# Block inversion of the recurrent mixer moved from GpSimd to VectorE, in six pieces between the steps of the scan

## What was changed

`invert_blocks` runs on VectorE instead of GpSimd, with the same 60 operations, cut into six pieces that stand in steps 4 to 9 among the operations that were there. The semaphore between stages counts two stages for a pair instead of three. The off-diagonal products (`rw_off`) and their copy move from step 9 to step 2, into PSUM bank 2 instead of bank 4. SyncE issues the loads of w0 and w1 earlier in its list, w0 behind the scaling of B0 and w1 behind that of B1, and without the wait for the tail blocks.

```diff
--- before.py
+++ after.py
@@ -477,6 +477,7 @@
                 plan.add("act", "rw_tk", p, 1, width=2, bank=6)
             if goes_on:
                 plan.add("dve", "rw_lead", n, width=2, bank=4)
+                plan.add("act", "rw_off", n, width=2, bank=2)
         elif i == 3:
             if p >= 0:
                 plan.add("act", "rw_inv", p, 2, width=4, bank=4)
@@ -505,11 +506,8 @@
                 plan.add("dve", "rw_g", n, 2, width=2, bank=6)
             if follows:
                 side(n + 1, "sum_ex", 0, 4)
-        elif i == 9:
-            if follows:
-                side(n + 1, "sum", 1, 6)
-            if goes_on:
-                plan.add("act", "rw_off", n, width=2, bank=4)
+        elif i == 9 and follows:
+            side(n + 1, "sum", 1, 6)
         elif i == 10:
             if follows:
                 side(n + 1, "sum_ex", 1, 4)
@@ -1098,12 +1096,12 @@
             if m < RW_PAIRS:
                 sp.wait_ge(sem("rw_factors"), factored(n, "T1"))
                 load_pair("k", m)
+                sp.wait_ge(sem("rw_scaled"), rw_scaled(n, "B", 0))
+                load_pair("w0", m)
+                sp.wait_ge(sem("rw_scaled"), rw_scaled(n, "B", 1))
+                load_pair("w1", m)
                 sp.wait_ge(sem("rw_bonus_weighed"), n + 1)
                 load_pair("rows", m)
-                full(sp, "rw_tail", n)
-                sp.wait_ge(sem("rw_scaled"), rw_scaled(n, "B", 1))
-                load_pair("w0", m)
-                load_pair("w1", m)
                 load_pair("r", m)
                 sp.wait_ge(sem("rw_scaled"), rw_scaled(n, "T", 0))
                 load_pair("a0", m)
@@ -1425,7 +1423,7 @@
             loaded(pool, "k", p)
             loaded(pool, "rows", p)
             if p >= 1:
-                pool.wait_ge(sem("rw_blocks_stage"), 3 * p - 2)
+                pool.wait_ge(sem("rw_blocks_stage"), 2 * p - 1)
             G.tensor_tensor(kk, RW_IN["k"], across(rw_rows[:, 0, :], NT), ALU.mult).then_inc(sem("rw_keys_weighed"), 1)
 
         def scale_keys(p):
@@ -1441,19 +1439,6 @@
             full(pool, "rw_side", p, "sum_ex", z)
             G.tensor_tensor(RW_IN[f"w{z}"], kk, RW_IN[f"a{z}"], ALU.mult).then_inc(sem("rw_factors"), 1)
             pool.wait_ge(sem("rw_factors"), factored(p, f"B{z}"))
-
-        def invert_blocks(p):
-
-            pool.wait_ge(sem("rw_blocks_stage"), 3 * p + 1)
-            for j in range(1, SUB - 1):
-                shape = [P, j, SUB - 1 - j]
-                rest = Y[:, 0:j, j + 1:SUB]
-                kept = arena[:, kept_at:kept_at + j * (SUB - 1 - j)].rearrange("p (c r) -> p c r", c=j)
-                link(G.tensor_tensor(kept, Y[:, j:j + 1, j + 1:SUB].to_broadcast(shape), Y[:, 0:j, j:j + 1].to_broadcast(shape), ALU.mult))
-                ins = G.tensor_tensor(rest, rest, kept, ALU.subtract)
-                if j + 1 < SUB - 1:
-                    link(ins)
-            ins.then_inc(sem("rw_blocks_stage"), 1)
 
         def factors(p, z):
 
@@ -1512,9 +1497,6 @@
                 scale_values(n)
             if m < RW_PAIRS:
                 weigh_keys(m)
-            if n < RW_PAIRS:
-                invert_blocks(n)
-            if m < RW_PAIRS:
                 scale_keys(m)
             if p >= 1:
                 read_out(p - 1)
@@ -1899,7 +1881,7 @@
         def inverse(p, g):
 
             ps = four_banks(full(act, "rw_inv", p, g), CH)
-            act.wait_ge(sem("rw_blocks_stage"), 3 * p + 3)
+            act.wait_ge(sem("rw_blocks_stage"), 2 * p + 2)
             tiles = inverse_of(p, g).rearrange("p (h j) s -> p h j s", j=RW_TILES)
             for z, solved, to in ((0, G2, slice(0, SUB)), (1, G1, slice(3 * SUB, 4 * SUB))):
                 lead = solved[:, 0:2 * NT, :].rearrange("p (h k) s -> p h k s", h=2)[:, :, RW_TILES * g:RW_TILES * (g + 1), :]
@@ -1967,6 +1949,8 @@
             elif i == 2:
                 if p >= 0:
                     turned_keys(p, 1)
+                if goes_on:
+                    off_blocks(n)
             elif i == 3 and p >= 0:
                 inverse(p, 2)
             elif i == 4:
@@ -1990,11 +1974,8 @@
                     group_values(n, 1)
                 if follows:
                     side(n + 1, "sum_ex", 0)
-            elif i == 9:
-                if follows:
-                    side(n + 1, "sum", 1)
-                if goes_on:
-                    off_blocks(n)
+            elif i == 9 and follows:
+                side(n + 1, "sum", 1)
             elif i == 10:
                 if follows:
                     side(n + 1, "sum_ex", 1)
@@ -2802,11 +2783,21 @@
             taken(dve, "rw_tail", p)
             V.transpose(Y, blocks.rearrange("p s c -> p c s")).then_inc(sem("rw_blocks_stage"), 1)
 
+        def invert_blocks(p, lo, hi):
+
+            if lo == 1:
+                dve.wait_ge(sem("rw_blocks_stage"), 2 * p + 1)
+            for j in range(lo, hi):
+                shape = [P, j, SUB - 1 - j]
+                rest = Y[:, 0:j, j + 1:SUB]
+                kept = arena[:, kept_at:kept_at + j * (SUB - 1 - j)].rearrange("p (c r) -> p c r", c=j)
+                link(V.tensor_tensor(kept, Y[:, j:j + 1, j + 1:SUB].to_broadcast(shape), Y[:, 0:j, j:j + 1].to_broadcast(shape), ALU.mult))
+                link(V.tensor_tensor(rest, rest, kept, ALU.subtract))
+
         def turn_blocks(p):
 
             if p >= 1:
                 taken(dve, "rw_inv", p - 1, 2)
-            dve.wait_ge(sem("rw_blocks_stage"), 3 * p + 2)
             link(V.memset(Y.rearrange("p c r -> p (c r)")[:, 0:SUB * SUB:SUB + 1], -1.0))
             link(V.transpose(G1.rearrange("p s c -> p c s"), Y))
             V.transpose(G2.rearrange("p s r -> p r s"), Y.rearrange("p c r -> p r c")).then_inc(sem("rw_blocks_stage"), 1)
@@ -2877,15 +2868,19 @@
                 mask_tail(n)
             elif i == 4 and goes_on:
                 sum_bonus(n)
+                invert_blocks(n, 1, 7)
             elif i == 5:
                 if goes_on:
+                    invert_blocks(n, 7, 12)
                     mask_g(n, 0)
                 if p >= 1 or follows:
                     sum_squares(p)
             elif i == 6 and goes_on:
+                invert_blocks(n, 12, 15)
                 mask_g(n, 1)
                 mask_rb(n, 1)
             elif i == 7 and goes_on:
+                invert_blocks(n, 15, 20)
                 mask_rb(n, 2)
             elif i == 8:
                 if p >= 1:
@@ -2893,7 +2888,10 @@
                 if follows:
                     key_scales(m)
                 if goes_on:
+                    invert_blocks(n, 20, 25)
                     mask_g(n, 2)
+            elif i == 9 and goes_on:
+                invert_blocks(n, 25, 31)
             elif i == 10:
                 if goes_on:
                     turn_blocks(n)
@@ -3579,7 +3577,7 @@
         def join(p, g):
 
             ps = four_banks(open_("rw_x", p, g), SUB)
-            pe.wait_ge(sem("rw_blocks_stage"), 3 * p + 3)
+            pe.wait_ge(sem("rw_blocks_stage"), 2 * p + 2)
             taken(pe, "rw_off", p)
             for j in range(RW_TILES):
                 for hd in range(2):
@@ -3751,6 +3749,7 @@
                         taken(pe, "rw_side", n, "B", z)
                         taken(pe, "rw_side", n, "K", z)
                     blocks_of(n, "rw_lead", True)
+                    blocks_of(n, "rw_off", True)
             elif i == 3:
                 if p >= 0:
                     inverse(p, 2)
@@ -3779,11 +3778,8 @@
                     g_products(n, 2)
                 if follows:
                     side(n + 1, "sum_ex", 0)
-            elif i == 9:
-                if follows:
-                    side(n + 1, "sum", 1)
-                if goes_on:
-                    blocks_of(n, "rw_off", True)
+            elif i == 9 and follows:
+                side(n + 1, "sum", 1)
             elif i == 10:
                 if follows:
                     side(n + 1, "sum_ex", 1)
```

## The computation

```python
def _rwkv_step(S, inp):
    r, w, kk, kka, kt, v = inp
    sk = jnp.einsum('bhij,bhj->bhi', S, kk)
    S = S * w[:, :, None, :] - sk[..., None] * kka[:, :, None, :] + v[..., None] * kt[:, :, None, :]
    return S, jnp.einsum('bhij,bhj->bhi', S, r)

def _rwkv_scan(S0, seqs, reverse):
    xs = tuple(jnp.swapaxes(t, 0, 1) for t in seqs)
    S, y = lax.scan(_rwkv_step, S0, xs, reverse=reverse)
    return S, jnp.swapaxes(y, 0, 1)

...
        kk = heads(k * k_k.astype(f32))
        kk = kk / jnp.maximum(jnp.linalg.norm(kk, axis=-1, keepdims=True), 1e-12)
        kt = heads(k)[None] * (1 + (a - 1) * heads(k_a.astype(f32)))
...
        S_f, y_f = _rwkv_scan(S0[0], (r, w[0], kk, kk * a[0], kt[0], v), False)
        S_b, y_b = _rwkv_scan(S0[1], (r, w[1], kk, kk * a[1], kt[1], v), True)
```

## The kernel as it stood

| | before |
|---|---|
| median of 3 runs | 4390.8 us (4381.14 to 4395.94) |
| the profiled execution | 4390.8 us, span 4389.5 us |
| mean granted clock of TensorE | 0.933 of full speed |
| busy, whole span: PE / DVE / ACT / POOL | 90% / 32% / 24% / 29% |
| first round (p = -1, no scan), 3119 to 3201 us | 82.00 us, POOL busy 59.91 us |
| one round of the scan (p = 3), 3441.6 to 3523.2 us | 81.60 us |
| busy in that round: PE / DVE / ACT / POOL | 56.89 / 44.48 / 31.90 / 65.24 us |
| granted clock in that round | 0.80 |
| last round (p = 7, no inversion), 3687 to 3781 us | 94.00 us |

### One profiled run, no edit

One profiled execution on the slowest core, in us unless ns is written; L12 is line 12 of the kernel. 1 busy time (PEld: TensorE's weight loads), 2 busy tenths in 40 slices (PEclk: granted clock), 3 DMA queues, 4 the chain that ended last, 5 costly groups with the idle time before them and its releaser, 6 DMA issues. The chain is left out here.

```text
span 4389.5 us, 76765 instructions
## 1 busy us (share of the span) xinstructions
PE 3930.2 (90%) x32827; PEld 2474.1 (56%) x32827; DVE 1421.1 (32%) x2784; ACT 1038.8 (24%) x2228; POOL 1294.4 (29%) x1294
## 2 busy tenths in 40 slices
PE   8989999998999799999699999999476776879999
PEld 7977877877888444564233333444365565434443
DVE  4333332233234221363200112404354554232223
ACT  2032111102200322462211221203243333131111
POOL 4324322423444201210111110013777877110000
PEclk9999999999999899999799999999787777889999
DMA  4244221222222312452799998325111110259999
GB/s 161 83 169 146 77 77 58 96 82 92 77 96 77 91 39 55 139 164 72 274 348 345 345 350 334 124 96 151 66 51 32 42 51 18 99 227 408 408 405 367
DMA packets 277199, 701.28 MB, mean 160 GB/s; under 512 B 27488, under 2 KB 78080, under 8 KB 276608
## 3 DMA queue, kind: packets, MB, share of 16 engines
q1 hardware_dynamic: 250608, 637.58, 39.4%
q0 software_dynamic: 26256, 58.79, 5.0%
HBM read 654.61 MB, written 38.93 MB: 158 GB/s over the span
## 5 line engine op out<-in xcount | busy, mean ns | idle before, releaser
L2966 PE MATMUL banks<-ring,arena 128*128 128x512 f32 x1248 | 541.9, 594 | 0.4 <-DVE arena L2512 0.4
L3007 PE MATMUL banks<-arena 128*128 128x256 f32 x2256 | 506.0, 380 | 3.2 <-DVE arena L2067 2.4
L3399 PE MATMUL banks<-ring,arena 128*64 128x512 f32 x2048 | 473.8, 601 | 13.2 <-DMA ring<-in_moe_w 8.0
L3007 PEld LDWEIGHTS banks<-arena 128*128 128x128 f32 x2256 | 435.0, 199 | 58.4 <-issue 3.1
L2966 PEld LDWEIGHTS banks<-ring,arena 128*128 128x128 f32 x1248 | 235.8, 191 | 288.7 <-issue 286.0
L3007 PE MATMUL banks<-ring,arena 128*128 128x256 f32 x1584 | 356.4, 383 | 1.9 <-DVE arena L2376 1.6
L3007 PEld LDWEIGHTS banks<-ring,arena 128*128 128x128 f32 x1584 | 314.6, 216 | 36.4 <-DVE arena L2376 2.4
L3399 PEld LDWEIGHTS banks<-ring,arena 128*64 128x64 f32 x2048 | 140.6, 137 | 328.1 <-issue 322.1
L1262 POOL TENSOR_TENSOR arena<-ring 128x1024 f32<-128x1024 f32 x47 | 117.2, 2493 | 637.9 <-PE banks L3007 621.6
L3007 PE MATMUL banks<-arena,ring 128*128 128x256 f32 x1280 | 283.0, 379 | 1.2 <-ACT arena L1649 0.7
L3425 PE MATMUL banks<-ring,arena 128*64 128x512 f32 x1024 | 260.7, 661 | 6.9 <-ACT arena L1818 6.9
(11 more groups left out here) (458 smaller groups left out, 5765.6 us busy)
## 6 DMA issues: line engine op xcount, KB each, us to landing
ring<-in_moe_w SPq DMA_DIRECT2D x768, 512.0 KB, 9.0
ring<-in_w_in SPq DMA_DIRECT2D x21, 2048.0 KB, 7.8
ring<-in_ada_w SPq DMA_DIRECT2D x12, 2048.0 KB, 8.1
ring<-in_ada_w SPq DMA_DIRECT2D x24, 1024.0 KB, 5.4
ring<-in_w_up SPq DMA_DIRECT2D x8, 2048.0 KB, 8.1
ring<-in_w_down SPq DMA_DIRECT2D x8, 2048.0 KB, 7.9
ring<-in_na_w_qkv SPq DMA_DIRECT2D x6, 2048.0 KB, 7.9
ring<-in_w_in SPq DMA_DIRECT2D x8, 1024.0 KB, 6.5
```

The source lines that it names most:

```text
L2966: ins = mm(ps[:, 0:ncol], lhs(k), rhs(k), start=(k == 0 and first), stop=(k == nk - 1))
L3007: ins = mm(ps[:, HW * j:HW * (j + 1)], lhs[:, k, j, :] if len(lhs.shape) == 4 else lhs[:, k, P * j:P * (j + 1)], rhs[:, k, :], start=(star ...
L3399: ins = mm(ps, x_chosen[:, b, k, 0:CAP_L], w[x][:, n * W:(n + 1) * W], start=(k == 0), stop=(k == KD - 1))
```

## Expected

The prediction took GpSimd's inversion, with read_out behind it, to close the round's loop. Roughly 1.5 us a round plus 1.5 from faster TensorE gave 21 us over seven rounds; with 9 from the first, 30 us: 4361 us, range 4325 to 4400.

## Timing with the edit

The edit cost 0.7% of the run time.

| | before | after |
|---|---|---|
| median | 4390.8 us (4381.14 to 4395.94) | 4422.78 us (4414.95 to 4424.09) |
| ratio, 95% interval | | 1.007 (1.0054 to 1.0088) |
| span of the profiled execution | 4389.5 us | 4418.7 us |
| busy DVE / POOL over the span | 1421.1 / 1294.4 us | 1602.6 / 1051.3 us |

The change made the kernel 0.7% slower, about 31 us.

What follows compares the result with a forecast made beforehand.

Steps and rivals of the forecast that it cites:

- the moved products: Off-diagonal products, moved to step 2 of the mixer's rounds: charged about 1.5 us a round.
- the bound and what came back: Steps 10 and 11: GpSimd's inversion loop makes TensorE idle 7.39 us for read_out; 7 us of idling a round return.
- the first round: Mixer's first round, where no scan competes: the shorter inversion, with GpSimd free beside it, gives about 9 us.
- the price of the operations: Inversion's 60 operations on VectorE: about 0.16 us fixed and 1 ns an element, about 20 us, 22 with gaps.
- steps 4 to 9 were to grow by 4 us a round: Inversion on VectorE in steps 4 to 9: about 17 us of idle time there leaves an estimated growth of 4 us.
- The rival that was named and given too little: Steps 8 and 9: small VectorE operations wait for GpSimd, seven rounds grow about 4 us each, 4410 us; slower 0.13.
- the clock that the vanished gap would give back: Slow TensorE stretch behind the read_out gap: without the gap part of it returns, about 1.5 us a round.

## Looking back

### Why the prediction was wrong

It said 4361 us, faster by 0.7%; the kernel took 4422.78 us and became slower by 0.7%. Step times below run from one state update of the scan to the next, in one profiled execution of each kernel, summed over the seven rounds that prepare a next pair.

**The main cause** is that the inversion, moved to VectorE, stands among the state updates of the scan and costs there at least what it had cost on GpSimd. The forecast's sum gave its move a gain of 40 us and charged 10.5 us for the moved products. Measured, the move without that of the products (the earlier loads of w0 and w1 stayed with it) made the kernel 0.5% slower (ratio 1.005, 1.0031 to 1.007), a loss of about 22 us; made on top of the move of the products, it lost about 10 us (ratio 1.0047 to 1.007, with intervals that overlap). It gave steps 10 and 11 their time back, and it lengthened steps 4 to 9 by more. With the inversion left out of the changed kernel, in one run, steps 4 to 9 fell from 284.5 to 212.4 us and the kernel took 4335.46 us. Left out on both sides, it had cost 71 us on GpSimd and costs 93 us on VectorE with the products in step 9, and 69 and 79 us with them in step 2. The moved products are a cost of their own: alone in the old kernel 0.47% (20 us), and put back in the new one they returned about 9 us, again with intervals that overlap. Of the 31 us that the kernel lost, neither move can be called the larger share.

**Right: the bound and what came back.** The forecast said that GpSimd's inversion closes a loop that ends in a TensorE wait of 7.39 us for read_out, and that this wait and a part of the slow TensorE stretch behind it would return, some 8.5 us a round in all. Steps 10 and 11 up to the next round's first state took 148.2 us before and 101.4 after, so 6.7 us a round came back. This is the larger part of the forecast, a little less than was said. With the inversion left out of the kernel before, the same stretch fell to 93.8 us, which shows the bound. The faster TensorE came too: in one round the granted clock of the stretch rose from 0.64 to 0.84, and six transposes took 0.85 us instead of 1.51.

**Right: the first round.** It was to give 9 us, with no scan to delay. The first state of the scan came 8.3 us earlier, of which 7.4 us were won in this round.

**Right: the price of the operations.** The 60 operations were priced at 0.16 us each and 1 ns an element from rows of other operations, 22 us with gaps. Where GpSimd was idle they took that: 0.19 us for 30 elements, 0.39 for 220, 0.41 for 240. All 60 were busy 24.5 us a pair, as those beside GpSimd took longer. The Trainium skill, in "VectorE: DVE Perf Modes", section "The TRN2 errata", gives (N+151)/0.96 ns for an addition of two float32 tensors, thus an estimated 0.407 us for 240 elements; by that rule, the trace agrees with its 0.41 us.

**Wrong, the step that failed: steps 4 to 9 were to grow by 4 us a round.** They grew by 8.1 (227.9 to 284.5 us over seven rounds), and by 9.2 (to 292.0) with the products left in step 9, while steps 10 and 11 gave back 6.7 and 7.0. The forecast took VectorE's 17 us of idle time in these steps as one pool and laid 20 to 22 us of work against it, which is a growth of 3 to 5 us. But each step closes for itself: the state of step i has to be done before TensorE can form u of step i+1, and the idle time of step 9 is no use to step 5. Step 5 grew by 3.1 us a round (25.1 to 46.7 in the sum), although no operation in it waited for GpSimd: its piece of 4.0 us stood in a step that had taken 3.6 us on average, its masks and sums came behind the piece, and TensorE waited for them. Step 8 grew by 3.6 us a round (48.7 to 73.9). Steps 4 and 7 grew by 0.7 and 0.6, and steps 6 and 9 hardly moved; with the products left in step 9, these two grew by 0.4 and 0.5.

**The rival that was named and given too little.** The forecast's way to a slower kernel was that small operations wait for GpSimd's long ones in steps 8 and 9, for up to 7 us a round, so that each round grows by about 4 us and the time is 4410 us; its chance of slower was 0.13. In step 8 it happened, in a round as follows: five operations of 198 to 220 elements took 6.73 us instead of 1.87, each ending just behind a GpSimd operation of 1.1 to 1.7 us. The same five waited in five of the seven rounds; in step 9 only two operations did, both in the last round. With three of GpSimd's operations there cut to 8 elements, step 8 fell from 11.4 to about 8.9 us a round and the ratio from 1.007 (1.0054 to 1.0088) to 1.0045 (1.0027 to 1.0063). So about 11 of the 31 us may be waits for those three operations; the intervals overlap, and the fall of step 8, 15.2 us in all, is the firmer figure. The row that showed the effect stood ahead of the forecast: a scaling of 768 elements took 1.97 us beside GpSimd and 0.96 alone. What was missed is that the wait is paid for each operation, so that splitting work into sixty dependent operations exposes it to every GpSimd operation in the stretch. By the Trainium skill, in "SBUF — State Buffer", section "Who interferes with whom", a VectorE instruction with two SBUF inputs contends with a GpSimd instruction that reads SBUF, and the one that comes second is blocked for the whole of the other's instruction. By that rule, the trace agrees: each of the five slow operations ended 0.2 to 0.3 us behind a GpSimd one, while a pair of state updates, with one input in PSUM, kept its 0.48 us beside GpSimd and the product of two SBUF inputs behind it took 1.18 us instead of 0.29:

```profile
3521.43 0.48 DVE L2828 SCALAR_TENSOR_TENSOR arena<-banks,arena 128x64 f32<-128x64 f32 x2
3521.94 1.18 DVE L2834 TENSOR_TENSOR arena<-arena 128x128 f32<-128x128 f32 x1
```

```profile
3520.55 2.41 POOL L1448 TENSOR_TENSOR ring<-ring 128x768 f32<-128x768 f32 x1
```

The waits are not all of it. With both last pieces done before GpSimd starts, none of their operations waited, and the kernel stayed at ratio 1.0072 (1.0048 to 1.0096). Reordering the work so that these waits are avoided gave nothing that shows; where the time reappeared is open.

**The moved products, 1.5 us a round: too small for steps 2 and 3, within reach for the whole.** Steps 2 and 3 took 29.5 us more over the seven rounds, 4.2 a round. But a step's growth is not the price of the kernel: with the products put back into step 9, step 2 fell from 65.8 to 36.0 us, and the whole kernel won only 9 us, as neighbouring steps grew. In the whole, the 10.5 us of the forecast stand against 9 us in the new kernel and 20 us in the old one. TensorE has two costs in steps 2 and 3. Its granted clock there was 0.50 to 0.64 in the seven rounds (0.50 to 0.84 before), so most of that stretch ran at 1.2 GHz. And in long rows of these products it stood still without waiting for any engine. The timeline of PE in step 2 of a later round of the changed kernel:

```profile
3612.12 0.74 PE L3574 MATMUL banks<-arena 64*32 64x32 f32 x63
3616.48 1.76 PE L3574 MATMUL banks<-arena 64*32 64x32 f32 x128 [3.62 <-issue]
3622.81 0.26 PE L3574 MATMUL banks<-arena 64*32 64x32 f32 x1 [4.57 <-issue]
3623.05 0.69 PE L3660 MATMUL banks<-arena,ring 64*64 64x64 f32 x8
```

192 small matmuls in a row took 10.9 us, of which 8.2 were such gaps. Summed over the scan's rounds, the waits view of PE has these gaps on the line of these products before and then after:

```profile
PE banks L3576 <- issue: 18.1, 11, 4.4
```

```profile
PE banks L3574 <- issue: 27.2, 13, 4.6
```

The trace shows what ends them. Besides the data it has a queue named instruction, which moved 264 packets of 16 KB in the whole execution. In each of these gaps above 1 us, 9 before and 12 after, one packet of this queue landed 1.2 to 1.6 us ahead of the gap's end. The DMA view of the two gaps above, from 3612.86 to 3616.48 us and from 3618.24 to 3622.81 us, has one each, beside hundreds of packets of the pairs' loads:

```profile
q1 hardware_dynamic: 342, 0.80, 58.6%
q8 instruction: 1, 0.02, 1.5%
```

```profile
q1 hardware_dynamic: 569, 1.10, 65.6%
q8 instruction: 1, 0.02, 1.2%
```

The view does not name the engine that the instructions are for. But the packet came at the same distance in all 21 gaps, though this queue moved only one in 6.5 to 7 us, which leaves little room for chance: TensorE stood there until its next instructions had been loaded. Nine of the 29.5 us are the difference of the gaps. The move of the products alone did not lengthen them: made in the kernel before, it left them at 18.4 us and still cost 20 us in the whole. They were long in the two kernels that have both the products in step 2 and the earlier loads of w0 and w1 (27.2 us, and 25.4 without the inversion), but no run moved these loads by themselves, so what lengthened them stays open.

**Not foreseen: the clock in steps 4 to 9.** Before, TensorE ran steps 4 to 9 at a granted clock between 0.89 and 1.00; with VectorE as the limit it was 0.75 to 0.80 in the full rounds, and with the inversion left out 0.91 to 0.99 again. The forecast counted only the clock that the vanished gap would give back. The four matmuls of the sum, which now stand behind a wait of 3.77 us for VectorE, took 2.90 us instead of 1.56. That the clock fell with VectorE's delays is shown; what it added to the time is not, as no run changed it alone.

### What to carry to other kernels

Work that is put between the steps of a serial scan has to be laid against the slack of each step, not against the idle time of the stretch. The first piece that is longer than its step's slack delays everything, and masks queued behind it delay TensorE too. Small dependent operations with two SBUF inputs ran at their price only where GpSimd was idle: in step 8 each one beside it took about 1.3 us instead of 0.4. To know what moving work can bring, leave it out once on each side: here it cost 71 us where it was and 93 where it went, though the operations themselves had become cheaper. And where a change has two parts, try each alone: here the cost of either depended on whether the other was made, 22 or 10 us for the inversion and 20 or 9 for the products.

### What the runs showed of the hardware that was not expected

- An operation of VectorE with 128x220 elements, both inputs in SBUF, took 0.39 us with GpSimd idle and 1.53 beside one GpSimd operation of 1.48 us; the cost followed the length of GpSimd's operation, not its own.
- TensorE stood for 3.62 and 4.57 us within one row of 192 small matmuls. By the trace it waited for its instructions: in every such gap above 1 us, 9 before and 12 after, one 16 KB packet of the instruction queue landed 1.2 to 1.6 us ahead of the gap's end. In the two long ones that packet set out 1.2 and 2.2 us into the gap, while the loads of the next pair kept the DMA engines busy. In all, the gaps took 18.1 us before and 27.2 after.
- The same 96 products with 96 others ahead of them cost more than apart: moved in the old kernel, they lengthened step 2 by 13.3 us over seven rounds, and step 9 gave only 4.2 back. The instruction gaps did not grow with that (18.1 and 18.4 us).
- In one round the granted clock of TensorE was 1.00 over steps 4 to 9 before and 0.75 after, when waits of 1.5 to 3.8 us for VectorE came between its work. It was busy for 25.10 of 31.90 us before and for 30.88 of 42.30 after.
